# A fused two-block transformer kernel: the third and fourth tile of RWKV chunks move to the PSUM banks of the first two

## The chip, the cores and the metric

The kernel is one program on one core of a Trainium2 chip. TensorE multiplies matrices into PSUM, VectorE, ScalarE and GpSimd do the elementwise work (GpSimd not on PSUM), and SyncE issues the DMAs. PSUM has eight banks of 512 float32 per partition. The metric is the device time of one execution in microseconds; the median of three runs of the kernel before is 2945.6 us (2943.43 to 2950.13).

## The reference

Two blocks over 512 tokens of width 1024, each of depth 2. The first block (sliding-window attention, forgetting attention, mLSTM and a feed-forward net) is not touched. Each layer of the second block is

```python
h = x @ w_in
sb_cols, mla_cols, rwkv_cols = jnp.split(h, [SB_COLS, SB_COLS + MLA_COLS], axis=-1)
o_sb = ...      # stick-breaking attention, 4 heads
o_mla = mla_mixer(mla_cols, ...)    # softmax attention, 4 heads, causal
o_rwkv = rwkv7_mixer(rwkv_cols, ...)
mix = jnp.concatenate([o_sb, o_mla, o_rwkv], axis=-1) @ w_o
x = layer_norm(DEEPNORM_ALPHA * x + mix, ln1_g, ln1_b)
...             # feed-forward with a causal convolution, second layer norm
```

and the part that the change concerns is the RWKV-7 recurrence with its group norm and gate:

```python
def step(state, inp):
    r_t, w_t, k_t, v_t, kk_t, a_t = inp
    sa = jnp.einsum('bhvk,bhk->bhv', state, -kk_t)
    state = (state * w_t[:, :, None, :] + sa[..., None] * (kk_t * a_t)[:, :, None, :]
             + v_t[..., None] * k_t[:, :, None, :])
    return state, jnp.einsum('bhvk,bhk->bhv', state, r_t)
_, ys = lax.scan(step, init, ...)
y = ((y - mu_y) * lax.rsqrt(var_y + RWKV_GN_EPS)) * gn_g + gn_b
y = (y + bonus) * g
```

## The kernel before

The four layers run one after another. Most of each is dense products of 128x512 float32r with weights split in a high and a low part. Between the input products and the output product of a layer lies its mixer; between two fences (all four engines wait for each other) the mixer's work is laid out as Python generators, one per piece and engine, and `turns` lets each generator emit instructions up to its next `yield`, round after round. Each engine has its own in-order queue, so the rounds fix the order on every engine, and semaphores do the rest. `flags` and the gates (`gates_of`, `gates_post`) say in which round a generator may begin.

In a mixer of the second block the generators are `latent` (MLA's inputs), `stick` (stick-breaking attention), `strand(2)` and `strand(3)` (the MLA attention units, four each, largest first, the last of them for query block n = 0), `features` (RWKV's per-token inputs), `prep(t)` for tiles t = 0 to 3, `scan`, `post(t)` and `joint`.

A tile is 128 tokens, which is two chunks of 64. `prep(t)` turns the recurrence within its chunks into matrices: products of 64x64 in pairs of quadrants (`pairs`), masks, then the inverse of a triangular matrix by five levels (`lev`; each level is one product `q` with a copy by ScalarE, then two products with subtractions by VectorE, and a mask by GpSimd), then the products that give the transition and the input of each chunk. `scan` carries the state over the chunks: six steps of 8 products and one addition on VectorE. `post(t)` adds the carried state, and on VectorE, ScalarE and GpSimd does the group norm, the bonus and the gate, with the product by `g2` on TensorE. `joint` begins the output product.

Before, `prep(t)` uses the PSUM banks 2t and 2t+1. The MLA strands own banks 4 to 7, so tiles 2 and 3 wait for flags `("at", 2)` and `("at", 3)`, set when a strand's last unit is written, and begin together. `scan` uses bank 0; `post(0)` and `post(1)` use banks 1, 2 and 3, `post(2)` and `post(3)` the banks of their tiles. Lines of the profile: L570 is the helper for a matmul (any `mm`), L573 a transpose, L1134 and L1184 the products of `prep` after the levels, L771 and L764 the scores and masks of attention, L1380 a `tensor_tensor` of VectorE, L2170 an activation of ScalarE, L2742 a `tensor_tensor` of GpSimd. LN, R, SC and HA are tiles in SBUF in which the pieces of tiles 0 to 3 lie (tiles 0 and 1 mostly in LN and R, tiles 2 and 3 in R and SC), RAW holds raw weights and the buffers of the MLA units, SM small statistics.

Of the kernel before, what the change touches and what calls it, by code (L numbers as in the profile page):

```python
# [274 lines left out]
def program(nc, ap):  # L275
# [3 lines left out]
    with ctx:  # L279
# [245 lines left out]
        def gates_of(t):  # L525

            return {"feat"} if t < 2 else {"feat", ("at", 2), ("at", 3)}

        def gates_post(t):
            return {("states", t | 1), ("at", 2), ("at", 3)}  # L530

# [30 lines left out]
        def tensor(pe):  # L562
# [246 lines left out]
            def strand(i, units, lag=0):  # L809
                for _ in range(lag):  # L810
                    yield
                for u in units:
                    while u.fq is not None and "fox" not in flags:
                        yield
                    while u.fq is None and u.sink is None and "mla" not in flags:
                        yield
                    yield from attend(i, u)
                flags["at", i] = True
# [288 lines left out]
            def prep(l, t):  # L1107
                b0, b1 = 2 * t, 2 * t + 1
# [33 lines left out]
                if t >= 2:  # L1142
                    pe.wait_ge(s.at_y[t], n["at", t])
# [46 lines left out]
            def scan(l):  # L1190

                for t in range(4):
                    while ("ready", t) not in flags:
                        yield
                    pe.wait_ge(s.pr_a[t], 11 * l + 11)
                    pe.wait_ge(s.pr_g[t], 7 * l + 6)
                    for ch in range(2):
                        i = 2 * t + ch
                        if 0 < i < 7:
                            if i > 1:  # L1200
                                pe.wait_ge(s.sc_k, 6 * l + i - 1)
                            Z0 = rk["XN"][(i - 1) // 2][:, 256 * ((i - 1) % 2):256 * ((i - 1) % 2) + 256]
                            M = rk["XT"][t][:, 256 * ch:256 * ch + 256]
                            for c in range(4):
                                for g in range(2):
                                    gs = slice(64 * g, 64 * g + 64)
                                    ins = mm(bank(0)[gs, c * 64:(c + 1) * 64], M[gs, c * 64:(c + 1) * 64],
                                             Z0[gs, c * 64:(c + 1) * 64])
                            ins.then_inc(s.sc_p, 1)
                            yield  # L1210
# [33 lines left out]
            def joint(l):  # L1244
# [4 lines left out]
                pe.wait_ge(s.sc_k, 6 * l + 6)  # L1249
                pe.wait_ge(s.po_z, 4 * l + 2)  # L1250
# [118 lines left out]
        def vector(v):  # L1369
# [262 lines left out]
            def strand(i, units, lag=0):  # L1632
                for _ in range(lag):
                    yield
                for u in units:
# [4 lines left out]
                    yield from attend(i, u)  # L1640
# [317 lines left out]
            def prep(l, t):  # L1958
                XT, XN, T1, PT, QM_ = (rk[x][t] for x in ("XT", "XN", "T1", "PT", "QT"))
                b0, b1 = 2 * t, 2 * t + 1  # L1960
# [35 lines left out]
            def scan(l):  # L1996
                for t in range(4):
                    while ("ready", t) not in flags:
                        yield
                    v.wait_ge(s.pr_a[t], 11 * l + 10)  # L2000
                    for ch in range(2):
                        i = 2 * t + ch
                        if 0 < i < 7:
                            Z1 = rk["XN"][t][:, 256 * ch:256 * ch + 256]
                            v.wait_ge(s.sc_p, 6 * l + i)
                            tt(Z1, Z1, bank(0, 256), ALU.add).then_inc(s.sc_k, 1)
# [4 lines left out]
            def post(l, t):  # L2011
# [12 lines left out]
                tt(yg[rr], hg[rr], pair_bank((2, 2, 4, 6)[t], 0)[rr], ALU.add).then_inc(s.po_a, 1)  # L2024
# [17 lines left out]
                tt(yf, yf, bank((1, 1, 4, 6)[t]), ALU.mult).then_inc(s.po_z, 1)  # L2042
# [114 lines left out]
        def scalar(a):  # L2157
# [197 lines left out]
            def strand(i, units, lag=0):  # L2355
                for _ in range(lag):
                    yield
                for u in units:
# [4 lines left out]
                    yield from attend(i, u)  # L2363
# [178 lines left out]
            def prep(l, t):  # L2542
                XN, T1, LT = (rk[x][t] for x in ("XN", "T1", "LT"))
                b0, b1 = 2 * t, 2 * t + 1
# [33 lines left out]
            def scan(l):  # L2578
                for t in range(4):
                    while ("ready", t) not in flags:  # L2580
# [152 lines left out]
        def gpsimd(g):  # L2733
# [77 lines left out]
            def strand(i):  # L2811
                while "mla" not in flags:
                    yield
                yield from idle(28, ("at", i))
# [47 lines left out]
            def scan(l):  # L2862
                for t in range(4):
                    while ("ready", t) not in flags:
# [213 lines left out]
```

## Time and profile before

| | us |
|---|---|
| median of 3 runs | 2945.6 |
| the profiled execution | 2942.48 |
| its span | 2940.5 |
| TensorE busy | 2806.0 (95%) |
| VectorE busy | 1444.5 (49%) |
| ScalarE busy | 987.5 (34%) |
| GpSimd busy | 170.7 (6%) |

The profiled execution took 2.0 us more than its span, and 3.1 us less than the median. The page gives averages; the two mixers of the second block are about 200 us each (from about 1500 and from about 2320 us), and within them a matmul of 64x64 takes the place of the dense one. A wait there is read from the timeline: a row in square brackets names how long the engine was idle and who released it. The granted clock of TensorE is given as a share of 2.4 GHz: 1.00 is that, 0.50 is 1.2 GHz.

### The profile page before, as it was taken

What the parts mean: (1) busy time and instruction counts of PE and PEld (TensorE: products, weight loads), DVE (VectorE), ACT (ScalarE), POOL (GpSimd) and SP (SyncE); (2) the same over time, 40 slices, a digit from 0 to 9 for tenths busy, and PEclk for the clock granted to TensorE, in tenths of its full rate; (3) what the DMA queues carried; (4) which work ended last, traced back from release to release, by engine and by line L of the source; (5) the groups of instructions that cost most, each with busy time, mean ns of one, the idle gap of its engine ahead of it and who ended that gap; (6) DMA issues with size and microseconds to landing.
All of it is one profiled execution on the core that took longest, in us unless ns stands there. A gap on an engine that the chain in (4) does not pass through costs nothing.

```text
span 2940.5 us, 45217 instructions
## 1 busy us (share of the span) xinstructions
PE 2806.0 (95%) x20028; PEld 2310.1 (79%) x20028; DVE 1444.5 (49%) x2266; ACT 987.5 (34%) x1490; POOL 170.7 (6%) x166
## 2 busy tenths in 40 slices
PE   8999999999999999999989799999999997899998
PEld 7877888878777888887758778888787587788887
DVE  4575434444465443433454574343634545753436
ACT  4343422232334333222352234232324432242422
POOL 0200000001100000000003300000000023100000
PEclk9998999999979999999989899999999998999999
DMA  5102222223003322221000123222121001132221
GB/s 197 43 1 96 86 100 98 89 75 113 15 1 113 111 90 100 101 92 50 23 1 3 46 99 129 100 87 101 62 89 41 1 3 46 73 120 105 91 101 58
DMA packets 31011, 216.83 MB, mean 74 GB/s; under 512 B 3680, under 2 KB 3936, under 8 KB 6368
## 3 DMA queue, kind: packets, MB, share of 16 engines
q1 hardware_dynamic: 30816, 213.94, 20.2%
q8 instruction: 158, 2.59, 0.4%
q14 instruction: 37, 0.30, 0.0%
HBM read 211.83 MB, written 2.10 MB: 73 GB/s over the span
## 4 chain that ended last, share of the span: by engine, by line
PE 88%; DVE 8%; ACT 2%; issue 1%; DMA 0%; PEld 0%; ACTq 0%; PEldq 0%; SPq 0%; DVEq 0%
PE PS L570 81%; PE PS L573 3%; PE PS L771 2%; DVE SC L1380 1%; DVE X L1388 1%; DVE R L1380 1%; DVE SM L1391 1%; PE PS L854 1%; PE PS L1134 1%; PE PS L1184 1%; DVE SM L1380 1%; DVE LN L1380 0%; PE PS L764 0%; ACT LN L2170 0%; ACT H L2170 0%
## 5 line engine op out<-in xcount | busy, mean ns | idle before, releaser
L570 PE MATMUL PS<-H,SPL 128*128 128x512 f32 (+1 forms) x4560 | 1051.2, 391 | 5.3 <-DVE H L1388 3.8
L570 PEld LDWEIGHTS PS<-H,SPL 128*128 128x128 f32 (+1 forms) x4560 | 849.3, 187 | 187.4 <-issue 6.8
L1380 DVE TENSOR_TENSOR SPL<-RAW,SPL 128x2048 fp32r<-128x2048 f32 (+3 forms) x192 | 429.6, 2239 | 674.5 <-ACT SPL L2170 672.4
L2170 ACT ACTIVATE SPL<-RAW 128x2048 fp32r<-128x2048 f32 (+3 forms) x192 | 358.1, 1869 | 778.5 <-PE PS L570 742.1
L570 PE MATMUL PS<-SPL,Uu 128*128 128x512 f32 x2592 | 589.8, 389 | 0.0
L570 PEld LDWEIGHTS PS<-SPL,Uu 128*128 128x128 f32 x2592 | 486.6, 188 | 100.9
L570 PE MATMUL PS<-SPL,H 128*128 128x512 f32 (+2 forms) x2016 | 431.8, 374 | 3.1 <-DVE SPL L1380 1.6
L570 PEld LDWEIGHTS PS<-SPL,H 128*128 128x128 f32 x2016 | 363.1, 189 | 70.0 <-DVE SPL L1380 2.1
L2170 ACT ACTIVATE R<-PS 128x512 f32<-128x512 f32 (+1 forms) x154 | 88.4, 584 | 192.3 <-PE PS L570 160.5
L1380 DVE TENSOR_TENSOR R<-R,PS 128x512 f32<-128x512 f32 (+1 forms) x98 | 64.7, 660 | 107.9 <-PE PS L570 92.5
L2170 ACT ACTIVATE Uu<-R 128x512 fp32r<-128x512 f32 x108 | 68.3, 632 | 141.4 <-DVE R L1380 141.4
L1380 DVE TENSOR_TENSOR Uu<-R,Uu 128x512 fp32r<-128x512 f32 x108 | 74.8, 692 | 80.1 <-ACT Uu L2170 80.1
L570 PE MATMUL PS<-R,SC 64*64 64x64 f32 (+1 forms) x1600 | 97.9, 249 | 1.9 <-ACT SC L2170 1.9
L570 PE MATMUL PS<-R 64*64 64x64 f32 (+2 forms) x1824 | 75.1, 234 | 22.9 <-DVE R L1380 9.3
L570 PEld LDWEIGHTS PS<-R,SC 64*64 64x64 f32 (+1 forms) x1600 | 91.4, 164 | 6.2 <-ACT SC L2170 3.2
L570 PEld LDWEIGHTS PS<-R 64*64 64x64 f32 (+1 forms) x1824 | 62.5, 142 | 36.5 <-issue 19.0
L1388 DVE SCALAR_TENSOR_TENSOR X<-PS,SM,X 128x512 f32<-128x512 f32 x64 | 47.9, 749 | 70.5 <-PE PS L570 70.5
L2742 POOL TENSOR_TENSOR HA<-HA,CST 128x64 f32<-128x64 f32 x16 | 8.5, 564 | 1241.2 <-ACT HA L2170 1241.2
L1388 DVE SCALAR_TENSOR_TENSOR R<-SM,PSM,R 128x512 f32<-128x512 f32 x88 | 66.0, 751 | 15.0 <-ACT R L2169 13.5
L2170 ACT ACTIVATE R<-R 128x512 f32<-128x512 f32 (+3 forms) x58 | 41.5, 719 | 76.8 <-DVE R L1388 72.5
L1380 DVE TENSOR_TENSOR R<-R 128x512 f32<-128x512 f32 (+1 forms) x84 | 55.4, 668 | 15.9 <-ACT R L2170 15.7
L1380 DVE TENSOR_TENSOR LN<-LN,PS 128x512 f32<-128x512 f32 (+3 forms) x62 | 35.5, 573 | 55.6 <-PE PS L570 55.6
(239 smaller groups left out, 2530.1 us busy)
## 6 DMA issues: line engine op xcount, KB each, us to landing
RAW<-in_wA SPq DMA_DIRECT2D x84, 1024.0 KB, 4.8
RAW<-in_wB SPq DMA_DIRECT2D x84, 1024.0 KB, 4.8
RAW<-in_wAo SPq DMA_DIRECT2D x8, 1024.0 KB, 5.0
RAW<-in_wBo SPq DMA_DIRECT2D x8, 1024.0 KB, 4.9
LN<-in_ln SPq DMA_DIRECT2D x4, 1024.0 KB, 5.8
P<-in_pB SPq DMA_DIRECT2D x2, 1920.0 KB, 8.3
RAW<-in_wBm SPq DMA_DIRECT2D x4, 704.0 KB, 4.0
X<-in_x SPq DMA_DIRECT2D x4, 512.0 KB, 5.1
```

The lines of the kernel that those rows point to most:

```text
L570: return pe.matmul(out, l_, r_, start=start, stop=stop)
L573: return pe.transpose(out, i, C("ident"))
L771: ins = pe.matmul(ps[:, h, :], l_, r_, start=u.sink is None, stop=u.sink is not None, skip_group_check=True)
L854: ins = pe.matmul(bank(6 + i // 4)[:, (i % 4) * 128:(i % 4 + 1) * 128], src[:, th:th + 1].to_broadcast([128, 128]), C("ident"), start=Fals ...
L1134: ins = pe.matmul(bank(b0 + ch)[64 * g:64 * g + 64, o + c * 64:o + (c + 1) * 64], lq(q, rr), rq(q, rr), start=(n_ == 0), stop=(n_ == len(o ...
L1184: ins = pe.matmul(bank(b0)[rr, hq(q):hq(q) + 64], lq(q, rr), rq(q, rr), start=(n_ == 0), stop=(n_ == 1), skip_group_check=True)
L1380: return v.tensor_tensor(out, a, b, o)
L1388: return v.scalar_tensor_tensor(out=out, in0=a, scalar=sc, in1=b, op0=o0, op1=o1)
L1391: return v.tensor_reduce(out=out, in_=a, op=o, axis=AX.X)
L2170: return a.activation(out, in_, f, scale=scale)
L2742: return g.tensor_tensor(out, a, b, o)
```

## The change

Tiles 2 and 3 take the banks of tiles 0 and 1 (`prep_banks`: 0 and 1 for even t, 2 and 3 for odd t). They no longer wait for the end of the strands but for a new flag `late`, set when the last unit of a strand has emitted its first piece: tile 2 besides for `("ready", 0)`, tile 3 for `("states", 1)`, and on TensorE for the last copy out of those banks (`pr_a`), tile 3 also for the third step of the scan. The scan uses bank 2 up to its third step and bank 0 from then on, and its first step waits for tile 1 to be ready, where it had waited for tile 0. The group norms (`post`) use the MLA units' banks: 4 and 5 for tiles 0 and 2, 6 and 7 for tiles 1 and 3; so `post(0)` and `post(1)` wait for the strands' last output (`at_y`), `post(2)` and `post(3)` for the gates of tiles 0 and 1 (`po_z`). No arithmetic is added or removed: every engine emits as many instructions as before.

```diff
         def gates_of(t):
-            return {"feat"} if t < 2 else {"feat", ("at", 2), ("at", 3)}
+            if t < 2:
+                return {"feat"}
+            return {"feat", ("late", 2), ("late", 3), ("ready", 0) if t == 2 else ("states", 1)}
...
+        def prep_banks(t):
+            return 2 * (t % 2), 2 * (t % 2) + 1
+
+        def post_bank(t):
+            return 4 + 2 * (t % 2)
+
+        def scan_bank(i):
+            return 2 if i <= 3 else 0
...
             def strand(i, units, lag=0):
-                    yield from attend(i, u)
+                    for _ in attend(i, u):
+                        yield
+                        if u is units[-1]:
+                            flags["late", i] = True
                 flags["at", i] = True
...
             def prep(l, t):
-                b0, b1 = 2 * t, 2 * t + 1
+                b0, b1 = prep_banks(t)
...
                 if t >= 2:
-                    pe.wait_ge(s.at_y[t], n["at", t])
+                    pe.wait_ge(s.pr_a[t - 2], 11 * l + 11)
+                if t == 3:
+                    pe.wait_ge(s.sc_k, 6 * l + 3)
...
             def scan(l):
                 for t in range(4):
-                    while ("ready", t) not in flags:
+                    while ("ready", max(t, 1)) not in flags:
                         yield
-                    pe.wait_ge(s.pr_a[t], 11 * l + 11)
+                    pe.wait_ge(s.pr_a[max(t, 1)], 11 * l + 11)
...
-                                    ins = mm(bank(0)[gs, c * 64:(c + 1) * 64], M[gs, c * 64:(c + 1) * 64],
+                                    ins = mm(bank(scan_bank(i))[gs, c * 64:(c + 1) * 64], M[gs, c * 64:(c + 1) * 64],
...
             def post(l, t):
-                b = (2, 2, 4, 6)[t]
+                b = post_bank(t)
                 pe.wait_ge(s.pr_g[t], 7 * l + 7)
-                pe.wait_ge(s.pr_a[b // 2], 11 * l + 11)
-                if t == 1:
-                    pe.wait_ge(s.po_a, 4 * l + 1)
+                if t < 2:
+                    pe.wait_ge(s.at_y[2 + t], n["at", 2 + t])
+                else:
+                    pe.wait_ge(s.po_z, 4 * l + t - 1)
...
-                if t == 1:
-                    pe.wait_ge(s.po_z, 4 * l + 1)
-                elif t:
-                    pe.wait_ge(s.po_a, 4 * l + t + 1)
-                mm(bank((1, 1, 4, 6)[t]), GD[:, t * 128:(t + 1) * 128], par(PB, P, "g2")).then_inc(s.po_g, 1)
+                pe.wait_ge(s.po_a, 4 * l + t + 1)
+                mm(bank(b), GD[:, t * 128:(t + 1) * 128], par(PB, P, "g2")).then_inc(s.po_g, 1)
...
             def joint(l):
                 pe.wait_ge(s.sc_k, 6 * l + 6)
+                pe.wait_ge(s.pr_a[2], 11 * l + 11)
+                pe.wait_ge(s.pr_a[3], 11 * l + 11)
                 pe.wait_ge(s.po_z, 4 * l + 2)
```

The same gates and bank functions go into the generators of VectorE, ScalarE and GpSimd.

TensorE, at the end of the first two tiles of the first mixer. The rows begin with the last mask of the scores of the last MLA units (L764). Of these the one with LN alone and x8 is a step of the scan, `CST,RAW` and `SC,RAW` are the transposes and the outputs of the MLA units. Before:

```order
L764 MATMUL PS<-MASKS 128x128
L570 MATMUL PS<-LN 64x64 x8
L570 MATMUL PS<-R,LN 64x64 x8
L573 MATMUL PS<-CST,RAW 128x128 x4
L570 MATMUL PS<-SC,RAW 128x64 x4
L570 MATMUL PS<-SC 64x64 x64
L570 MATMUL PS<-LN 64x64 x9
```

In the last of these rows the first `post` begins. Now (lines are 12 to 20 higher, L582 is the helper that was L570, L776 the one that was L764):

```order
L776 MATMUL PS<-MASKS 128x128
L582 MATMUL PS<-SC 64x64 x32
L582 MATMUL PS<-LN 64x64 x8
L582 MATMUL PS<-SC,R 64x64 x16
L582 MATMUL PS<-R,SC 64x64 x16
L582 MATMUL PS<-R,LN 64x64 x8
L582 MATMUL PS<-R 64x64 x16
L585 MATMUL PS<-CST,RAW 128x128 x4
L582 MATMUL PS<-HA,R 64x64 x16
L582 MATMUL PS<-R,SC 64x64 x16
L582 MATMUL PS<-SC 64x64 x32
L582 MATMUL PS<-SC,RAW 128x64 x4
```

The first products of tile 2 (`SC` x32) now stand before the second step of the scan, and the pieces of tile 2, one after another, between the scan and the last pieces of the MLA units; tile 3 begins (`SC` x32, second time) after the first level product of tile 2. `post(0)`, which stood right behind the first products of tiles 2 and 3, comes seven rows further down.

ScalarE, from the exponentials' neighbours in that stretch on; `RAW<-PS` is a copy for an MLA unit, `LN<-SC` the squares of the group norms of tiles 0 and 1, `SM<-SM` their roots, every `R<-PS` a copy of a tile of `prep`. Before:

```order
L2170 ACTIVATE RAW<-PS 128x256 x2
L2170 ACTIVATE R<-PS 128x512 x2
L2170 ACTIVATE LN<-SC 128x512 x2
L2170 ACTIVATE SM<-SM 128x8 x4
L2170 ACTIVATE R<-PS 128x2x4x64
L2170 ACTIVATE R<-PS 128x512
L2170 ACTIVATE R<-PS 128x2x4x64
L2170 ACTIVATE R<-PS 128x512
L2170 ACTIVATE Uu<-RAW 128x2048
```

Now:

```order
L2190 ACTIVATE RAW<-PS 128x256 x2
L2190 ACTIVATE R<-PS 128x2x4x64
L2190 ACTIVATE R<-PS 128x512 x3
L2190 ACTIVATE R<-PS 128x2x4x64
L2190 ACTIVATE R<-PS 128x512
L2190 ACTIVATE LN<-SC 128x512 x2
L2190 ACTIVATE R<-PS 128x512
L2190 ACTIVATE SM<-SM 128x8 x4
L2190 ACTIVATE R<-PS 128x512 x3
L2190 ACTIVATE Uu<-RAW 128x2048
```

Before, the squares and roots stood between the first copies of tiles 2 and 3; now two levels of tile 2 and the start of tile 3 are ahead of the squares, a level copy (of tile 2, level 2) stands between squares and roots, and other level copies behind.

## Rows read from the trace of the kernel before

**Rows 1.** Windows: length; busy us (count) PE, PEld, DVE, ACT, POOL; clock; DMA; GB/s.
```profile
1612.80:1697.30 84.50, 64.18 (x2035) 59.49 (x2031) 43.44 (x78) 19.90 (x40) 32.35 (x25) 0.88 0.11 40
2431.10:2511.30 80.20, 61.81 (x2035) 57.45 (x2032) 43.91 (x78) 19.90 (x40) 31.82 (x25) 0.89 0.12 43
```

**Rows 2.** Waits view, TensorE, first mixer: waiter, releaser, total us, times, longest.
```profile
PE PS L570 <- DVE SC L1380: 9.3, 5, 4.0
PE PS L570 <- DVE R L1380: 6.6, 5, 4.6
PE PS L570 <- issue: 1.8, 1, 1.8
PE PS L1134 <- issue: 1.8, 2, 1.3
```

**Rows 3.** Waits view, TensorE, second mixer.
```profile
PE PS L1134 <- issue: 1.4, 1, 1.4
```

**Rows 4.** Timeline, TensorE, first mixer: start, duration, line, tiles [idle before].
```profile
1612.79 0.63 PE L570 MATMUL PS<-LN 64*64 64x64 f32 x16
...
1618.03 1.34 PE L570 MATMUL PS<-SC,RAW 128*128 128x64 f32 x8
1619.31 3.55 PE L570 MATMUL PS<-SC 64*64 64x64 f32 x128
...
1630.02 1.13 PE L570 MATMUL PS<-SC,R 64*64 64x64 f32 x32 [4.58 <-DVE R L1380]
...
1642.16 1.97 PE L570 MATMUL PS<-HA,R 64*64 64x64 f32 x32 [3.99 <-DVE SC L1380]
...
1651.00 3.95 PE L570 MATMUL PS<-R 64*64 64x64 f32 x128
1654.79 2.10 PE L570 MATMUL PS<-R,SC 64*64 64x64 f32 x64
1656.72 3.90 PE L570 MATMUL PS<-R 64*64 64x64 f32 x128
```

**Rows 5.** Timeline, TensorE, second mixer.
```profile
2437.57 2.10 PE L570 MATMUL PS<-SC 64*64 64x64 f32 x128
```

**Rows 6.** Timeline, VectorE, first mixer.
```profile
1613.54 0.42 DVE L1380 TENSOR_TENSOR LN<-LN,PS 128x256 f32<-128x256 f32 x1 [3.59 <-PE PS L570]
...
1623.37 0.42 DVE L2023 COPY SC<-R 64x512 f32<-64x512 f32 x1 [3.66 <-PE PS L570]
...
1629.18 1.41 DVE L1380 TENSOR_TENSOR R<-PS,CST 128x512 f32<-128x512 f32 x2
...
1631.35 0.17 DVE L1385 TENSOR_SCALAR SM<-SM 128x8 f32<-128x8 f32 x1
...
1632.14 1.26 DVE L1385 TENSOR_SCALAR SM<-SM 128x8 f32<-128x8 f32 x1
...
1636.91 0.35 DVE L1380 TENSOR_TENSOR SM<-SM 128x8 f32<-128x8 f32 x2
...
1641.41 1.29 DVE L1380 TENSOR_TENSOR SC<-PS,CST 128x512 f32<-128x512 f32 x2
...
1652.20 0.69 DVE L1380 TENSOR_TENSOR R<-R,PS 128x512 f32<-128x512 f32 x1 [0.33 <-PE PS L570]
...
1655.60 2.29 DVE L1380 TENSOR_TENSOR L<-RAW,Uu 128x2048 fp32r<-128x2048 f32 x1
```

**Rows 7.** Timeline, ScalarE, first mixer.
```profile
1613.01 0.60 ACT L2170 ACTIVATE R<-PS 128x512 f32<-128x512 f32 x1 [1.27 <-PE PS L1184]
...
1655.93 0.60 ACT L2170 ACTIVATE R<-PS 128x512 f32<-128x512 f32 x1 [2.12 <-PE PS L570]
```

**Rows 8.** Timeline, GpSimd, first mixer.
```profile
1632.10 3.02 POOL L2742 TENSOR_TENSOR SC<-R,CST 128x512 f32<-128x512 f32 x2 [4.08 <-PE PS L570]
```

**Rows 9.** Windows view, TensorE alone: length, busy us (count), clock, DMA share, GB/s.
```profile
1608.00:1618.00 10.00, 8.53 (x240) 1.00 0.01 3
1642.00:1646.00 4.00, 3.84 (x72) 0.50 0.01 4
```

More of the change, by code:

```diff
@@ L1639, in strand @@
                         yield
-                    yield from attend(i, u)
+                    for _ in attend(i, u):
+                        yield
+                        if u is units[-1]:
+                            flags["late", i] = True
                     yield
@@ L1959, in prep @@
                 XT, XN, T1, PT, QM_ = (rk[x][t] for x in ("XT", "XN", "T1", "PT", "QT"))
-                b0, b1 = 2 * t, 2 * t + 1
+                b0, b1 = prep_banks(t)
                 while not flags.keys() >= gates_of(t):
@@ L1997, in scan @@
                 for t in range(4):
-                    while ("ready", t) not in flags:
+                    while ("ready", max(t, 1)) not in flags:
                         yield
@@ L2005, in scan @@
                             v.wait_ge(s.sc_p, 6 * l + i)
-                            tt(Z1, Z1, bank(0, 256), ALU.add).then_inc(s.sc_k, 1)
+                            tt(Z1, Z1, bank(scan_bank(i), 256), ALU.add).then_inc(s.sc_k, 1)
                             yield
@@ L2023, in post @@
                     v.tensor_copy(yf[0:64], rk["LT"][t][0:64])
-                tt(yg[rr], hg[rr], pair_bank((2, 2, 4, 6)[t], 0)[rr], ALU.add).then_inc(s.po_a, 1)
+                tt(yg[rr], hg[rr], pair_bank(post_bank(t), 0)[rr], ALU.add).then_inc(s.po_a, 1)
                 v.wait_ge(s.po_a, 4 * l + t + 1)
@@ L2041, in post @@
                 v.wait_ge(s.po_g, 4 * l + t + 1)
-                tt(yf, yf, bank((1, 1, 4, 6)[t]), ALU.mult).then_inc(s.po_z, 1)
+                tt(yf, yf, bank(post_bank(t)), ALU.mult).then_inc(s.po_z, 1)
                 yield
@@ L2362, in strand @@
                         yield
-                    yield from attend(i, u)
+                    for _ in attend(i, u):
+                        yield
+                        if u is units[-1]:
+                            flags["late", i] = True
                     yield
@@ L2543, in prep @@
                 XN, T1, LT = (rk[x][t] for x in ("XN", "T1", "LT"))
-                b0, b1 = 2 * t, 2 * t + 1
+                b0, b1 = prep_banks(t)
                 W, U = of_tile(KKv, t), of_tile(kF, t)
@@ L2579, in scan @@
                 for t in range(4):
-                    while ("ready", t) not in flags:
+                    while ("ready", max(t, 1)) not in flags:
                         yield
@@ L2813, in strand @@
                     yield
-                yield from idle(28, ("at", i))
+                yield from idle(22, ("late", i))
+                yield from idle(6, ("at", i))
             def features(l):
@@ L2863, in scan @@
                 for t in range(4):
-                    while ("ready", t) not in flags:
+                    while ("ready", max(t, 1)) not in flags:
                         yield
```

## The prediction

> **What bounds the kernel now.** I read the busy shares first: TensorE is busy 95% of the span, VectorE 49%. Outside the two mixers of the second block TensorE hardly stops, and the change touches nothing there, so the whole answer lies in two stretches, from the scan's first step to the transposes of the output product. The windows view gives their lengths and what TensorE did in them: 84.5 us with 64.2 busy, and 80.2 us with 61.8 busy, at a mean clock of 0.88 and 0.89 [rows 1]. The waits view names who ended the idle time: VectorE, with 9.3 and 6.6 us in the first stretch; 1.8 and 1.8 us (1.4 in the second stretch) carry the name issue, in which TensorE waited for nothing that the profile shows [rows 2, 3]. The timelines say where: between the first and the second products of tiles 2 and 3 lie 4.58 us, ahead of their first level 3.99 us [rows 4]. In both gaps VectorE works without a pause on the group norms of tiles 0 and 1: it begins with them at 1623.37 and frees tile 2's first mask only at 1629.18, and after that come the masks and roots until 1641.41 [rows 6]. So now the start of tiles 2 and 3 and the group norms of tiles 0 and 1 stand in one VectorE queue, with TensorE nearly idle beside them. The clock is the second cost: it was 1.00 from 1608 to 1618 and 0.50 in 1642 to 1646, right behind the long gap [rows 9]. The same 64 pair products took 3.55 us in the first mixer and 2.10 in the second, where the clock had not fallen [rows 4, 5]. A level product of 16 matmuls took 1.97 us at the low clock, where six of them, from 1651.00 to 1656.72, take 0.95 each at the full one [rows 4].
>
> **The sum's first term, work.** No instruction is added or removed, so TensorE's work stays. Of the 64.2 us in the first stretch I take off what the low clock added: 1.5 for the first 64 pair products (3.55 less 2.10), as much for those from 1630.02, 2.0 for the four level products from 1642.16, each 0.95 at full clock, and 0.7 for scan steps and the like between them; that is 5.7. A row before a gap also ends later than the next could have been issued, by 0.16 (the four level products at 1651.00 show 3.95, and the next starts 3.79 after them); with a dozen gaps 1.9. Left are 56.6 us of work at full clock [rows 1, 4, 5].
>
> **The second term, the new gaps.** I walk the new order on each engine with handoffs from the rows. VectorE starts 1.20 us after the start of the level product that it waits for (1651.00, 1652.20), which is 0.25 behind its last issue; ScalarE 1.14 (1654.79, 1655.93); a copy takes 0.60, and TensorE goes on 0.19 behind it (1656.72). VectorE's operations on 128x512 take 0.69 alone and 0.60 in a row (1.29 for two), a scan addition 0.42 [rows 4, 6, 7].
> - The scan's first step now waits for tile 1's last copy, which starts at 1613.01 and takes 0.60, where the step started at 1612.79: gap 0.9 [rows 4, 7]. The scores of the last MLA units stand behind it.
> - Tile 2 starts alone. Behind its first products stand the copy by ScalarE, then in VectorE's queue two small operations and the mask: 2.3 us, with one scan step (0.57) beside it: gap 1.7. Its third product waits for the scan's addition (0.2 and 0.42) and three masks (1.9) behind that: gap 2.6. The next mask leaves 0.4. Together 4.7.
> - Tile 3 joins. Twice TensorE waits for both subtractions of a level of tile 2 and a mask of tile 3 (0.95 and 0.65 behind the last product): 1.6 each; once for MLA outputs and three masks less two products: 0.7. Together 3.9.
> - The group norms of tiles 0 and 1. Their VectorE part up to the mean takes 5.8 us (1623.37 to 1629.18) [rows 6]. In ScalarE's queue tile 2's copy of level 2 now stands behind both squares, so it ends 0.65 and 0.6 and 0.2 later: 7.3 us from `post(0)`. Beside it TensorE has `post(1)`, a level product of tile 2 and two of tile 3, 3.3 us: gap 4.0. No such wait was there before, when the squares stood between whole tiles.
> - Roots, scale and gain of both (1636.91 to 1641.41, 4.5), bonus and gate (2.8) and four subtractions (2.4) are 9.7 us of VectorE, against 7.5 of TensorE: gap 2.2; the split of a weight (2.29) in the same queue [rows 6] gives 0.6 more.
> - The tail. Tile 3 runs two levels behind tile 2, so its last three products have only scan steps beside them. The waits are 0.8, 0.1, 0.4, 1.2, 0.9 and 0.9, each an addition (0.2 and 0.69) or a copy (0.25 and 0.60), or both, less what runs beside it: 4.3. Against this, two of the three last scan steps no longer stand alone in a chain of 1.3 us each; that is in the walk.
>
> Sum of gaps 20.6, where the first stretch has 84.5 less 64.2, that is 20.3, and 1.9 of tails. So the gaps don't shrink: the long ones are cut up. With 56.6 of work and 0.3 for the last addition the stretch is 77.5 us at full clock, 7.0 less than 84.5 and 2.7 less than 80.2. The difference is the low clock that is gone, and the waits named issue (3.6 and 1.4), which the walk leaves out. I take half of these to come back in the open, since gaps in the same place cover the rest: 2.5. Gain at full clock 7.0 + 2.7 - 2.5 = 7.2 us.
>
> **The third term, the clock.** I know no row for how it behaves with gaps of 1.7 and 2.6 us among short products. Below it costs nothing. The near row is that of 1608 to 1618: busy 8.5 of 10 us, and at once a fall (the next products ran at half) [rows 9, 4]. Tile 2's start has less work than that, so I expect a fall there, and a low clock until the gap of 2.6 is over and some products have run: half the price for 2 level products, 0.95 each, and 0.4 and 0.8 for the pair products of tiles 2 and 3: 3.1 us a mixer. Above, it stays low until the MLA outputs, 4.7, and falls again in the gap of 4.0, 2.0 more (two products). I take 3.1, twice 6.2.
>
> Sum: -7.2 + 6.2 = -1.0 us. The profiled execution, 2942.5, becomes 2941.5; the median lies 3.1 above it, so the forecast is 2944.6 us, where a difference under 0.2% (5.9 us) can't be told from none.
>
> Moved past other queues: SyncE's load of raw weights waits for the last MLA output, which comes at about 1632 instead of 1619.4 [rows 4]. It is needed at the split, by my walk at 1659.5, 27 us later. It costs nothing, with 20 us to spare over a load.
>
> **A rule weighed.** VectorE's scalar operation on 128x8 at 1632.14 took 1.26 us, where the same operation had taken 0.17 at 1631.35, and two operations of GpSimd beside it took 3.02 [rows 6, 8]. In the new order most of the norm's operations stand beside GpSimd's bonus and masks. The Trainium skill (SBUF — State Buffer, "Who interferes with whom") says that only the port pair which the two engines share makes engines wait, and that one of them holds it for a whole instruction; the trace agrees that something of that size is lost. That makes a rival below. It also has a rule against gaps (TensorE: Matmul & The Clock Gate, "HAM oscillation — how this bites in real kernels"): gaps in TensorE's work bring the clock down, which the rows of 1642 show.
>
> **The rivals.**
> - *The clock stays up.* The longest new gap is 4.0 us, the two old ones 4.6 and 4.0, with hardly any work between; the long gaps are where the rows show the fall. For it: the second mixer kept full clock through the same MLA pieces. Then the gain is 7.2, up to 9.7 if all waits named issue hide: 2938.4 to 2935.9. Faster.
> - *The clock stays down.* Short gaps never let it rise: 4.7 and 2.0 in each mixer, 13.4 in all, less 7.2: 6.2 slower, 2951.8. It decides from the place where the clock has not risen by the time of tile 3's first products. Against it: in 1642 to 1646 four level products in a row were enough to bring it back by 1651.
> - *VectorE and GpSimd in each other's way.* If one GpSimd operation of 1.5 us (3.02 for two) holds up the norm's chain, about 1.1 us each (1.26 less the 0.17 of the same operation at 1631.35), at four meetings a mixer (its bonus has four operations), that is 8.8; less 1.0: 7.8 slower, 2953.4. Against it: before, no more than two meetings cost the chain anything.
> - *The change doesn't do what it says:* tiles 2 and 3 begin no earlier. The order speaks against it; the time would be 2945.6.
>
> **Chances.** Forecast and the last rival 0.45, both within 0.2%. Clock up 0.30. Clock down 0.17, the port 0.08. So faster 0.30, same 0.45, slower 0.25. The range goes from 2935 (the first rival's best) to 2955 (a little above the two slow ones, which may add up in part); the forecast's own range is 2939 to 2951.
>
> **What would show it.** Right: the first product of tile 2 stands about 3 us behind the start of the scan; between `post(1)` and tile 2's level 2 TensorE waits about 4 us for ScalarE, behind the squares; the waits for VectorE remain near 16 us a mixer but none is over 3; both stretches are 74 to 84 us long. Wrong: if the stretches are shorter with the same low clock, the walk has too many waits; if the clock falls nowhere, the third term fails; if VectorE's small operations take over 1 us in the norms, the port is the cause.

## The result and the profile after

The changed kernel takes 2957.0 us (median of 11 runs, 2949.9 to 2968.7); the kernel before took 2945.6 us beside it (11 runs, 2937.3 to 2955.1). The ratio is 1.0035, 95% interval 1.002 to 1.005: slower, by some 11 us. The forecast was 2944.6 us with a range from 2935 to 2955. The ratio with its interval is the measure here and below; the ratio of two medians can differ from it by up to 0.0009. Measured again later, on the same chip as experiments 5 to 8, the ratio was 1.0039 (1.0025 to 1.0054).

The windows view of the profiled execution (its own time 2960.6 us, span 2958.6), for the same two stretches as [rows 1], from the wait of the scan's first step to the first transpose of the output product:

```profile
1618.09:1705.67 87.58, 64.79 (x2029) 60.45 (x2029) 47.20 (x78) 19.68 (x40) 31.97 (x26) 0.90 0.11 39
2439.63:2527.98 88.35, 66.92 (x2029) 62.51 (x2029) 45.86 (x78) 19.78 (x40) 32.00 (x26) 0.87 0.11 39
```

Both stretches grew: 84.5 to 87.6 us and 80.2 to 88.4, together 164.7 to 175.9, which is 11.2 us. That is close to the difference of the medians, 11.4. (The profiled executions differ by 18; the rest lies in code that the change doesn't touch, 5 us of it before 1500 us. Such code moves by itself: the part between the two stretches took 734.0 us here and 740.3 in the second execution below.) TensorE's busy time rose from 126.0 to 131.7 us for the same instructions, its idle time from 38.7 to 44.2. A second execution of the same kernel gave 84.71 and 88.10 us, 172.8 together: 128.8 busy, 44.0 idle. So the growth against the kernel before is 5.5 and 5.3 us of idle time, and 5.7 and 2.8 us of busy time; between the two executions of one kernel only the busy time differs. Of the kernel before there is one profile.

The waits of TensorE in the first stretch (waiter, releaser, total us, times, longest), which answer to [rows 2]:

```profile
PE PS L582 <- DVE R L1397: 7.7, 5, 2.7
PE PS L582 <- ACT R L2190: 7.2, 3, 5.8
PE PS L582 <- DVE SC L1397: 4.8, 4, 2.7
```

In place of two waits of 4 us and more for VectorE there is one of 5.8 for ScalarE and a row of 1 to 3 us. The timeline of TensorE in the first mixer (start, duration, line, tiles, idle before), beside [rows 4]:

```profile
1618.79 0.68 PE L582 MATMUL PS<-LN 64*64 64x64 f32 x16 [0.70 <-ACT R L2190]
...
1620.88 1.16 PE L582 MATMUL PS<-SC 64*64 64x64 f32 x64
...
1624.88 0.69 PE L582 MATMUL PS<-SC,R 64*64 64x64 f32 x32 [2.38 <-DVE R L1397]
...
1629.20 0.69 PE L582 MATMUL PS<-R 64*64 64x64 f32 x32 [2.71 <-DVE SC L1397]
...
1646.56 1.15 PE L582 MATMUL PS<-HA,R 64*64 64x64 f32 x32 [1.38 <-DVE SC L1397]
...
1658.38 3.62 PE L582 MATMUL PS<-R 64*64 64x64 f32 x64 [5.76 <-ACT R L2190]
...
1667.66 2.08 PE L582 MATMUL PS<-R 64*64 64x64 f32 x64
1670.63 1.15 PE L582 MATMUL PS<-R,SC 64*64 64x64 f32 x32 [0.89 <-DVE R L1397]
1674.48 1.18 PE L582 MATMUL PS<-R,SC 64*64 64x64 f32 x32 [2.70 <-DVE R L1397]
1675.46 4.51 PE L582 MATMUL PS<-R 64*64 64x64 f32 x96
...
1681.82 2.91 PE L582 MATMUL PS<-R 64*64 64x64 f32 x94
...
1697.85 0.69 PE L1149 MATMUL PS<-SC 64*64 64x64 f32 x32 [0.99 <-ACT R L2190]
1699.36 0.48 PE L1201 MATMUL PS<-R,SC 64*64 64x64 f32 x4 [0.81 <-DVE R L1397]
1699.63 0.42 PE L1201 MATMUL PS<-HA,SC 64*64 64x64 f32 x4
```

A matmul leaves two records in these views, so x64 is 32 products. The gaps stand where the prediction put them. The row to stop at is 1658.38: behind the longest gap 32 products take 3.62 us, where 32 of the same kind take 2.08 us at 1667.66. Behind the gap of 2.70 us 48 products take 4.51 us, where 47 take 2.91 at 1681.82. The same is seen in the tail, where tile 3's last products run alone behind gaps of under 1 us. Two windows lie in the first and the last of these places, and a third in tile 2's start in the second mixer (clock: third number from the end):

```profile
1655.10:1661.70 6.60, 3.32 (x62) 3.32 (x64) 5.42 (x10) 1.95 (x6) 1.33 (x2) 0.50 0.01 2
1699.50:1702.70 3.20, 3.20 (x62) 3.20 (x64) 0.00 (x0) 0.00 (x0) 3.12 (x3) 0.50 0.00 0
```
```profile
2447.00:2457.00 10.00, 7.62 (x165) 6.98 (x164) 3.05 (x7) 1.50 (x5) 1.26 (x1) 0.50 0.01 3
```

In the second execution the tail of the first mixer has the same gaps (0.99 and 0.81 us), and the clock stays up; its rows of four records take 0.28 us instead of 0.42:

```profile
1699.63 0.28 PE L1201 MATMUL PS<-HA,SC 64*64 64x64 f32 x4
```

In the second mixer of the first execution the longest gap is shorter, and the clock is down behind it as well:

```profile
2481.18 3.54 PE L582 MATMUL PS<-R 64*64 64x64 f32 x64 [4.65 <-ACT R L2190]
```

Ahead of the long gap VectorE has the norms of tiles 0 and 1; its timeline, and GpSimd's beside it:

```profile
1649.16 1.12 DVE L2043 COPY SC<-R 64x512 f32<-64x512 f32 x1 [2.66 <-PE PS L582]
...
1651.75 0.81 DVE L1401 TENSOR_SCALAR SM<-SM 128x8 f32<-128x8 f32 x1
1652.60 1.48 DVE L1397 TENSOR_TENSOR SC<-SC,SM 128x512 f32<-128x512 f32 x1
...
1655.56 0.90 DVE L1401 TENSOR_SCALAR SM<-SM 128x8 f32<-128x8 f32 x1
1656.49 0.69 DVE L1397 TENSOR_TENSOR SC<-SC,SM 128x512 f32<-128x512 f32 x1
```
```profile
1651.27 1.27 POOL L2765 TENSOR_TENSOR HA<-HA,P 128x512 f32<-128x512 f32 x1
1652.50 1.04 POOL L2765 TENSOR_TENSOR HA<-HA,SM 128x512 f32<-128x512 f32 x1
1653.61 1.59 POOL L2765 TENSOR_TENSOR HA<-HA,P 128x512 f32<-128x512 f32 x1
```

From 1649.16 to 1657.18 (the end of the last row, 1656.49 and 0.69) are 8.0 us, where the walk had 5.8. ScalarE's square of tile 1 waits for the end of it, and the copy that frees TensorE is next in its queue:

```profile
1654.12 0.63 ACT L2190 ACTIVATE LN<-SC 128x512 f32<-128x512 f32 x1 [4.83 <-DVE SC L1397]
1657.21 0.63 ACT L2190 ACTIVATE LN<-SC 128x512 f32<-128x512 f32 x1 [2.47 <-DVE SC L1397]
1657.75 0.58 ACT L2190 ACTIVATE R<-PS 128x512 f32<-128x512 f32 x1
```

### The profile page after: what moved, and what is told of

Its sections match the earlier page's. It is cut to its first block, busy times and chain, and to the rows that moved or that the text cites. A ratio compares the mean times of both kernels' runs of the same rounds, so it can differ in the third digit from the quotient of the medians.

```text
span 2958.6 us, 45215 instructions
## 1 busy us (share of the span) xinstructions
PE 2819.2 (95%) x20028; PEld 2321.9 (78%) x20028; DVE 1450.7 (49%) x2266; ACT 987.6 (33%) x1490; POOL 167.5 (6%) x166
## 4 chain that ended last, share of the span: by engine, by line
PE 88%; DVE 8%; ACT 2%; issue 1%; PEld 0%; ACTq 0%; PEldq 0%; DMA 0%; DVEq 0%; SPq 0%
PE PS L582 80%; PE PS L585 3%; PE PS L783 2%; DVE SC L1397 1%; DVE R L1397 1%; DVE X L1405 1%; DVE SM L1408 1%; DVE SM L1397 1%; PE PS L1201 1%; PE PS L1149 1%; PE PS L869 1%; DVE LN L1397 0%; PE PS L776 0%; ACT LN L2190 0%; ACT R L2190 0%
## 5 line engine op out<-in xcount | busy, mean ns | idle before, releaser
L582 PE MATMUL PS<-H,SPL 128*128 128x512 f32 (+1 forms) x4560 | 1052.4, 391 | 5.0 <-DVE H L1405 3.6
L582 PEld LDWEIGHTS PS<-H,SPL 128*128 128x128 f32 (+1 forms) x4560 | 850.2, 187 | 187.5 <-issue 6.5
L582 PE MATMUL PS<-SPL,Uu 128*128 128x512 f32 x2592 | 589.8, 389 | 0.0
L582 PEld LDWEIGHTS PS<-SPL,Uu 128*128 128x128 f32 x2592 | 486.5, 188 | 101.0
L582 PE MATMUL PS<-SPL,H 128*128 128x512 f32 (+2 forms) x2016 | 431.6, 374 | 3.1 <-DVE SPL L1397 1.6
L582 PEld LDWEIGHTS PS<-SPL,H 128*128 128x128 f32 x2016 | 362.9, 189 | 70.0 <-DVE SPL L1397 2.1
L582 PE MATMUL PS<-R 64*64 64x64 f32 (+2 forms) x1824 | 82.4, 249 | 31.4 <-ACT R L2190 12.4
L582 PE MATMUL PS<-R,SC 64*64 64x64 f32 (+1 forms) x1600 | 101.7, 249 | 9.1 <-DVE R L1397 7.2
L582 PEld LDWEIGHTS PS<-R,SC 64*64 64x64 f32 (+1 forms) x1600 | 94.3, 164 | 14.0 <-DVE R L1397 7.7
L582 PEld LDWEIGHTS PS<-R 64*64 64x64 f32 (+1 forms) x1824 | 69.4, 156 | 45.2 <-issue 15.5
```

Source lines behind the costliest of these rows:

```text
L582: return pe.matmul(out, l_, r_, start=start, stop=stop)
```

## The experiments

Each was timed in five rounds beside the kernel before, on one chip for the experiments of a group. Ratios are to the kernel before, from twelve executions of each experiment (six in experiment 6). "Stretches" are the two of [rows 1], added up, of one profiled execution; before they are 164.7 us. One execution can lie well off its kernel's median, so the ratio decides and the stretches only show where the time went.

### 1 to 4: the parts of the change, one at a time

**1, new banks alone.** All banks as in the change, but tiles 2 and 3 start when they did before.
```diff
-            return {"feat", ("late", 2), ("late", 3), ("ready", 0) if t == 2 else ("states", 1)}
+            return {"feat", ("at", 2), ("at", 3)}
```


> The new banks alone: tiles 2 and 3 wait again for the end of both MLA strands and begin together; group norms, scan and copies keep the banks of the changed kernel. If the early start is what costs (its order puts tile 2 alone, then the norms into the levels), the time goes back to that of the kernel before: ratio 1.000, stretch from the scan to the last additions 80 to 84 us in each mixer, 83 and 79 before, 85.3 and 86.0 in the changed one. If the banks cost (the wait of the scan's first step for tile 1's copy, post(0) and post(1) in the MLA banks), it stays near 1.003; the 0.9 us of that first wait, twice 0.9, remains in either case.

Measured: 2948.8 us, ratio 0.9998 (0.9986 to 1.0011); stretches 81.7 and 80.3, 162.0 together. The banks and the scan's later first step cost nothing that can be measured.

**2, tiles 2 and 3 together.** Both start at the new, early point, but neither ahead of the other.
```diff
-            return {"feat", ("late", 2), ("late", 3), ("ready", 0) if t == 2 else ("states", 1)}
+            return {"feat", ("late", 2), ("late", 3), ("states", 1)}
```


> Early start kept (beside the last MLA units), but tile 2 waits like tile 3 for the scan's third step, so both begin together. Theory S (the stagger costs: gaps of 2.4 and 2.7 us while tile 2 is alone, and tile 3's last products alone in the tail): 3 to 5 us less per mixer than the changed kernel, so about the time before or up to 4 us under it. Theory P (GpSimd and VectorE block each other in the group norms): the norms of tiles 0 and 1 still take about 8 us up to the mean and the time changes by less than 2 us a mixer from the changed kernel's. Theory N (the norms stand inside the levels instead of ahead of them): as P, no gain, the long gap only sits behind level 0.

Measured: 2943.7 us, ratio 0.9985 (0.9971 to 0.9999); stretches 161.0. Against the changed kernel's 1.0035 that is 0.005, some 15 us, more than theory S had (3 to 5 a mixer). So what loses is that tile 2 runs two levels ahead of tile 3. This version gives up most of the early start with it: tiles 2 and 3 begin 6.1 us behind the start of the stretch, where tile 2 began at 2.8 and tile 3 at 15.6 in the changed kernel, and both at 6.5 in the kernel before. What is left of it is that they begin ahead of the MLA units' last outputs and not behind them.

**3, GpSimd's bonus ahead of the norms.** GpSimd does its part of tiles 0 and 1 as soon as they are prepared, and so not beside VectorE's norms.
```diff
-                while not flags.keys() >= gates_post(t):
+                while not (("ready", t) in flags if t < 2 else flags.keys() >= gates_post(t)):
```


> The changed kernel, but GpSimd computes the bonus of tiles 0 and 1 (four operations of 1.04 to 1.27 us) as soon as the tile is ready, in its idle time beside the scan, not beside the group norms. Theory P: the VectorE chain from post(0)'s copy to post(1)'s difference shrinks from 8.0 to 6 us, TensorE's wait for ScalarE from 5.8 to about 4, 2 to 4 us less per mixer, 0.15 to 0.25% in all. Theories S and N: nothing changes within 0.1%, the small operations of VectorE keep their 0.8 to 1.5 us.

Measured: 2957.8 us, ratio 1.0036 (1.002 to 1.0052): no gain. Yet the profile shows what the port theory (P) says. VectorE's operations of the norms are short again, and the gap for ScalarE falls from 5.76 to 3.83 us:

```profile
1651.31 0.17 DVE L1401 TENSOR_SCALAR SM<-SM 128x8 f32<-128x8 f32 x1
1651.52 0.69 DVE L1397 TENSOR_TENSOR SC<-SC,SM 128x512 f32<-128x512 f32 x1
...
1653.68 0.17 DVE L1401 TENSOR_SCALAR SM<-SM 128x8 f32<-128x8 f32 x1
```
```profile
1655.78 3.68 PE L582 MATMUL PS<-R 64*64 64x64 f32 x64 [3.83 <-ACT R L2190]
```

The clock falls behind the gap of 3.83 us as it did behind 5.76 (3.68 us for 32 products). The stretches of this one execution were 168.7 us, 4 to 7 less than the changed kernel's, and their idle time 41.0 against 44. But this execution took 2953.9 us, 4 under the median of its set: six of the twelve lie at 2947.8 to 2954.1 with a mean clock of 0.964 to 0.967, six at 2961.4 to 2967.6 with 0.960 to 0.963. The two profiles of the changed kernel lie 4 and 6 us above theirs. So part of the difference in the stretches is the choice of the execution. Over the 12 runs the mean clock was 0.9633, against 0.9646 and 0.9637 in the two sets of the changed kernel; whether the lower clock is what ate the shorter waits was not settled.

**4, ScalarE's squares a round later**, so that tile 2's copy stands ahead of them.
```diff
             def post(l, t):
...
+                if t < 2:
+                    yield
                 a.wait_ge(s.po_m, 4 * l + t + 1)
                 act(rk["XT"][t], YB[:, t, 512:1024], ACT.Square).then_inc(s.n_sq, 1)
...
-                yield
+                if t >= 2:
+                    yield
```


> The changed kernel, but ScalarE emits the squares of the norms of tiles 0 and 1 one round later, behind the level copy that had stood behind them. Theory Q (ScalarE's queue makes the 5.8 us gap): the gap goes, 4 to 5 us less per mixer. Theory N (VectorE is what ends the wait, its chain of 8 us stands ahead of tile 3's subtractions): TensorE issues two more level products (1.9 us) and then waits for VectorE instead, 1.9 us less per mixer at the most, with a new wait of 3 to 4 us ended by VectorE.

Measured: 2954.0 us, ratio 1.0015 (1.0004 to 1.0026); stretches 168.7. The gap of 5.76 us becomes two, and both wait for VectorE now:

```profile
1660.87 1.97 PE L582 MATMUL PS<-R,SC 64*64 64x64 f32 x32 [3.79 <-DVE R L1397]
1663.66 1.97 PE L582 MATMUL PS<-R,SC 64*64 64x64 f32 x32 [0.82 <-DVE R L1397]
```

The squares' place in ScalarE's queue is worth about 0.002, 6 us of the 11, in this kernel. The clock falls behind this gap too (1.97 us for a row that takes 1.15 at full clock, 1670.63 of the changed kernel).

### 5 to 8: the clock, and combinations

**5, the changed kernel once more**, without an edit.

> The changed kernel once more, without an edit, beside the kernel before on the same chip as the next three. All theories: 1.0035 times the kernel before, within 1.002 to 1.005. It is the yardstick for the three others, and its profile shows how much the two stretches (85.3 and 86.0 us from the scan's first addition to tile 2's output product) move from one execution to the next.

Measured: 2959.3 us, ratio 1.0039 (1.0025 to 1.0054); stretches 172.8.

**6, products in the gaps.** TensorE gets products that nobody reads; only this is added.
```diff
+            def fill(k, b=7):
+                for _ in range(k):
+                    mm(bank(b)[0:64, 256:320], GD[0:64, 0:64], GD[0:64, 64:128])
...
                 for lev in range(5):
+                    fill({(3, 2): 8, (2, 4): 28}.get((t, lev), 0))
                     if lev:
...
+                    fill(72 if (t, lev) == (3, 0) else 0, 1)
                     pe.wait_ge(s.pr_a[t], 11 * l + 3 + lev)
...
+                fill(10 if t == 3 else 0)
                 pe.wait_ge(s.pr_a[t], 11 * l + 10)
...
+                fill(10 if t == 3 else 0)
                 pe.wait_ge(s.pr_v[t], 10 * l + 10)
```


> The changed kernel with extra products of 64x64 on TensorE whose results nobody reads, put ahead of waits of each mixer: 72 (about 4.4 us) into the gap of 5.8 us, 28 into that of 2.7, 8 into that of 0.9, and 10 each into the two of 1.0 and 0.8 in the tail. Theory clock: the low clock behind these gaps is what the forecast undersized; with TensorE busy the clock stays up behind 1655 us and in the tail, 10 to 13 us of low clock go in each mixer, worth half of that, so 5 to 6 us a mixer: 10 us faster than the changed kernel, no slower than the kernel before (2947). Rival waits: the chains of VectorE and ScalarE set the end and a low clock falls into their shadow; then nothing is gained, or 1 to 3 us are lost where a filling outlasts its gap: 2957 to 2960.

Measured: 2962.7 us, ratio 1.0051 (1.0031 to 1.0071), slower than either theory had it. As a test of the clock it was spoilt: one extra product took 0.11 us, and the 72 (some 8 us) outlasted their gap, as the first row shows, in which they stand between products of tile 2 and tile 3 without a pause. But the clock stayed up (0.98 and 0.96 in the two stretches):

```profile
1652.43 12.23 PE L582 MATMUL PS<-R 64*64 64x64 f32 x271
```
```profile
1620.20:1708.11 87.91, 74.14 (x2284) 70.28 (x2285) 46.56 (x78) 19.79 (x40) 31.13 (x26) 0.98 0.11 39
2442.32:2529.49 87.17, 75.06 (x2286) 71.28 (x2285) 45.75 (x78) 19.68 (x40) 30.84 (x26) 0.96 0.11 40
```

**7, together, and squares later** (edits 2 and 4).

> Two edits that were each tried alone: tiles 2 and 3 begin together (0.9985 of the kernel before), and ScalarE does the squares of tiles 0 and 1 a round later, behind the copy (worth 0.002 on the changed kernel). If the two costs are separate: 0.9965, 2939 us. If both act on the same wait (the norms' chain holds up the start of level 2, whichever copy is late): 0.9985 as with the first alone, 2944.

Measured: 2951.0 us, ratio 1.0007 (0.9996 to 1.0019); stretches 161.7. Neither expectation held: the edit that gained 0.002 on the changed kernel gains nothing here, and if anything costs as much. With the tiles together the first wait behind the norms is for VectorE (4.10 us), so a copy that comes earlier frees nobody; and a later wait for VectorE takes 3.59 us at 1672.74, where experiment 10 has 2.29 at the same place.

**8, together, squares later, bonus earlier** (edits 2, 4 and 3).

> The kernel with tiles 2 and 3 together and the squares later, and besides GpSimd begins the bonus of tiles 0 and 1 as soon as their preparation is over, so that it does not stand beside VectorE's norms. Theory port: the chain from the first difference to the mean falls from 7.3 us to 5.8 in each mixer, 3 us faster than the kernel without it. Rival: the chain is shorter, but GpSimd's masks of tiles 2 and 3 come later and VectorE or TensorE waits for them: no difference, or 1 to 2 us slower.

Measured: 2944.7 us, ratio 0.9995 (0.9982 to 1.0008). It lies 0.0012 under experiment 7, about the 3 us of the port theory, but the intervals overlap, so neither side is shown.

### 9 to 12: the clock again, and versions faster than before

**9, the fillings in their right size.** As in 6, into bank 5, with other numbers:
```diff
+                    fill({(3, 2): 4, (2, 4): 13}.get((t, lev), 0))
...
+                    fill({(3, 0): 36}.get((t, lev), 0))
...
+                fill(4 if t == 3 else 0)
...
+                fill(4 if t == 3 else 0)
```


> The changed kernel with extra products again, now sized by the profile of the first such kernel, where one of them took 0.11 us and not the 0.06 assumed, so that they outlasted the gaps by some 6 us a mixer: 36 (4.0 us) in the gap of 5.8 and 4.7 us, 13 (1.4) in that of 2.7, 4 each in three short ones. Theory clock: the low clock behind these gaps goes as it did in the first such kernel (3.4 and 6.8 us of it in the two stretches, where the changed kernel has 17 and 22), and now nothing is paid for it: the two stretches are 79 to 81 us, the time is 7 to 10 us under the changed kernel's, 2948 to 2951. Rival waits: the clock rises and the stretches stay at 83 to 86, the time at 2957.

Measured: 2952.3 us, ratio 1.0005 (0.9991 to 1.0019). The windows of the two stretches:

```profile
1611.65:1695.62 83.97, 67.22 (x2151) 62.80 (x2150) 46.80 (x78) 19.68 (x40) 30.91 (x26) 0.98 0.11 41
2429.93:2513.90 83.97, 69.00 (x2151) 64.35 (x2151) 45.70 (x78) 19.79 (x40) 31.01 (x26) 0.94 0.12 41
```

and its timeline in the places that were slow:

```profile
1644.17 6.23 PE L582 MATMUL PS<-R 64*64 64x64 f32 x136
1651.70 2.08 PE L582 MATMUL PS<-R 64*64 64x64 f32 x64 [1.31 <-ACT R L2198]
...
1691.02 0.28 PE L1209 MATMUL PS<-HA,SC 64*64 64x64 f32 x4
```

The 32 products behind the long gap take 2.08 us instead of 3.62, a row of four records in the tail 0.28 instead of 0.42. In the first row 72 of the 136 records are 36 extra products, 4.2 of the 6.2 us, so one takes 0.12 us, and the 61 of a mixer some 7. (Of the kernel's own, 32 take 2.08 us, 0.06 each. They alternate between quadrants, and the extra ones all lie in the same one; whether that is why they take twice as long was not tried.) Without these 14.3 us TensorE is busy 121.9 us, against 131.7 and 128.8; idle time and fillings together are 46.0 us, against 44.2 and 44.0. So no wait got shorter, the work got shorter: the stretches fall to 167.9 us, above the 158 to 162 that I had expected, and the ratio from 1.0037 (mean of the two measurements) to 1.0005, some 9 us, with an uncertainty of some 5. The profiled execution lies 5 us under its median; but the mean clock of all twelve is 0.9687, against 0.9646 and 0.9637. That is the low clock's price in the changed kernel, or most of it, since in the early gaps of the stretch, where no bank was free for fillings, some low clock is left. It is not the same as the clock's share of the 11 us: the kernel before had low clock too, and with fillings it was not run.

**10, tiles 2 and 3 together, once more** (edit 2).

> Tiles 2 and 3 together, without any other edit, once more beside the kernel before on the same chip as the next two. If it is a version faster than the kernel before, its ratio is under 1 again: 0.9985, 0.997 to 1.000. If the first measurement was chance, it is 1.000.

Measured: 2945.6 us, ratio 0.9983 (0.9968 to 0.9999), as expected; the row of each stretch, and the start of the tiles and the waits behind the norms in the first:

```profile
1618.48:1698.92 80.44, 63.56 (x2030) 59.10 (x2029) 44.67 (x78) 19.57 (x40) 32.31 (x26) 0.92 0.13 42
2433.44:2512.03 78.59, 62.33 (x2029) 57.84 (x2029) 44.70 (x78) 19.56 (x40) 32.27 (x26) 0.93 0.12 43
```
```profile
1624.56 2.10 PE L582 MATMUL PS<-SC 64*64 64x64 f32 x128
...
1650.45 3.68 PE L582 MATMUL PS<-R,SC 64*64 64x64 f32 x64 [4.17 <-DVE R L1397]
1654.83 5.75 PE L582 MATMUL PS<-R 64*64 64x64 f32 x128 [0.70 <-ACT R L2190]
```

Idle time is 33.1 us here, against 44: what the stagger adds in waits. The norms' slow operations are in it as well.

**11, together, with fillings** (edit 2, and in the level loop):
```diff
+                    fill({(2, 1): 34, (2, 3): 14}.get((t, lev), 0))
```


> Tiles 2 and 3 together, with 34 extra products (3.7 us) in the gap of 4.4 us ahead of the level behind the group norms and 14 (1.5 us) in that of 2.3 us. Theory clock: of the 17 us of low clock in each stretch about 10 go, worth 3 to 5 us a mixer: 7 us under the kernel without them. Rival: the low clock there lies beside VectorE's chain, and TensorE only reaches the next wait earlier: no difference, or 1 us slower.

Measured: 2944.8 us, ratio 0.9983 (0.9968 to 0.9999): the same as without; the stretches are 163.2 us. The clock of the stretches rose to 0.96, and the fillings fitted their gaps (0.59 and 0.66 us of wait are left in the first mixer). But what the rows behind them gained ended in the next wait, for ScalarE, which was 0.70:

```profile
1655.60 5.21 PE L582 MATMUL PS<-R 64*64 64x64 f32 x128 [2.44 <-ACT R L2195]
```

That is the rival's mechanism.

**12, together, bonus earlier** (edits 2 and 3).

> Tiles 2 and 3 together, and GpSimd's bonus of tiles 0 and 1 moved ahead of the norms, the squares where the change has them. Theory port: the norms' chain to the mean falls from 7.3 to 5.5 us and the time by 2 to 4 us against the kernel without it, 2940. Rival: GpSimd's masks of tiles 2 and 3 come later (the wait ahead of the third products grows by over 1 us) and nothing is left: 2944.

Measured: 2942.2 us, ratio 0.9977 (0.996 to 0.9993): the lowest of all, and with experiments 2, 10 and 11 one of four whose whole interval lies under 1. The norms' chain is 5.5 us in place of 7.1, and the gap behind the norms 2.23 in place of 4.17:

```profile
1647.11 3.17 PE L582 MATMUL PS<-R,SC 64*64 64x64 f32 x64 [2.23 <-DVE R L1397]
1652.68 6.36 PE L582 MATMUL PS<-R 64*64 64x64 f32 x128 [2.40 <-ACT R L2190]
```

But the next wait, for ScalarE, grows from 0.70 to 2.40, and the 0.0006 between it and experiment 10 is within both intervals, so neither side is shown. What is sure is that this version beats both kernels: the kernel before by about 0.2%, the changed one by about 0.6%.

## Why the prediction was wrong

I forecast 163.7 us for the two stretches (twice 77.5 and 3.1, and 2.5 for the waits named issue); they took 175.9 and, in the second execution, 172.8. Split as the windows view splits it:

| us, both mixers | before | forecast | measured |
|---|---|---|---|
| work at full clock, with the tails of rows | 117.0 | 117.0 | 117.0 (taken as right) |
| low clock | 9.0 | 6.2 | 14.7 and 11.8 |
| TensorE idle | 38.7 | 40.5 | 44.2 and 44.0 |

(Tails: 1.9 us a mixer, which the walk counts as gap and the view as busy. The row of the low clock is busy time less 117.0, so it takes over any error of that number.)

- **The third term, the clock, failed.** It had one fall, in tile 2's start, for 3.1 us a mixer. That fall came, at 1631 us in the first mixer and for a whole 10 us (2447 to 2457) in the second. But behind it came more: in each mixer behind the gap of the norms (1655 to 1662 in the first) and behind that of 2.70 (1675 to 1679), and in three of the four mixers profiled in the tail (1699 to 1703). My "above" case named the second of them and priced it at 2.0; the fall behind the gap of 2.70 and the tail I never considered. The change cut long gaps into short ones and I took that for a gain of clock; by the same work and tails, the low clock cost 9.0 us before and 11.8 to 14.7 after. It did not hold for longer (by the windows' mean clock some 38 us of the two stretches before, 40 and 34 after), but more work ran in it. Experiment 9 shows that this costs time and is not only a companion of the waits: the clock held up by empty work gives back some 9 us with every wait in place. It doesn't make the clock the cause of 9 of the 11 us, for against the kernel before half of the growth or more is idle time (the table). The rival "the clock stays down" had the size of the term nearly right, 13.4 us, with other places (the clock rose again and fell anew); with 2951.8 us it lacked the longer gaps. The port rival's 2953.4 lies nearer by its number alone. The Trainium skill (TensorE: Matmul & The Clock Gate, "HAM oscillation — how this bites in real kernels") counts a penalty of half the throttled time; where TensorE is busy throughout, the rows come near it (3.62 us for 2.08, a penalty of 1.5 us). Over the whole stretches they do not: 40 us at the low clock cost 14.7, as part of it fell into gaps.
- **The second term, the gaps, was 4 us short**, for both mixers. The places were right, and so was the order of size. The gap of the norms was 4.0 in the walk and is 5.8 and 4.7; tile 2's start 1.7 and is 2.4; roots, scale, bonus and masks 2.2 and 0.6 and are 0.9 and 2.7; the tail 4.3 and is about 4. The excess at the norms is the third rival's mechanism, and the rule cited there (SBUF — State Buffer, "Who interferes with whom", of the Trainium skill) agrees with the rows: with GpSimd elsewhere the gap is 3.8, as walked (experiment 3). But its size was far off: 2 us a mixer where the rival had 4.4, and taking it away did not move the median. The sign that I had named for it, a small operation of over 1 us in the norms, did appear (1.27 us at 1663.06), so that sign was too weak.
- **"The difference is the low clock that is gone"** was the sentence that hid the error. I took the low clock out of both stretches (5.7 us in the first), got a gain of 7.2, and only then asked where the new order would be slow. The gain at full clock was real only in so far as the clock stayed full.
- **The tail's cause lies in the stagger**, which the walk treated as given. I counted 4.3 us of waits in the tail and 4.7 at the start for tile 2 alone, but compared them with the old long gaps as if one had to be traded for the other. Experiments 2 and 10 keep the banks and drop the stagger, and with it tile 2's head start: idle time falls by 11 us, and the kernel is some 15 us faster than the changed one (0.9984 against 1.0037).
- **Right:** work unchanged; tile 2's first product 2.1 us behind the start of the scan (forecast about 3); the scan's first wait (0.70 us, forecast 0.9); the wait for ScalarE behind the squares; waits for VectorE without one over 3 us, if 12.5 us in the first mixer and not 16; no cost by the weight load; the banks themselves free (experiment 1). The last sign, both stretches 74 to 84 us long, failed: 87.6 and 88.4.
- **Open:** why experiment 3 shows 2 us less of norms in each mixer and the same median; why the low clock lands now here and now there (stretch 1 was 87.6 and 84.7 us in two executions of one kernel, with equal idle time); and how the 11 us against the kernel before divide between waits and clock, for which the one profile before and the two after are too few.

## What to carry to other kernels

Price the clock last and on the whole new order: for every gap of the new timeline ask what runs behind it, and price those products at the low clock (3.62 us for 2.08 here), the short gaps of a thinly filled tail included. The low clock cost by the work that ran in it, not by how long it lasted. A head start for one of two equal chains leaves the other alone at the end; where each chain has waits that the other fills, start both together, even if one of them could begin earlier. An engine that serves two chains from one queue (here ScalarE, squares ahead of a copy) makes the second wait for the slowest input of the first.

## What the runs showed of the hardware

- The clock fell behind gaps of 5.76, 4.65, 3.83, 3.79 and 2.70 us, and in three of four mixers in a tail of gaps between 0.2 and 1.0 us; in the fourth, with the same gaps, it stayed at 1.00. In the first mixer 61 products of 0.12 us, put into the gaps, kept it up in these places.
- Empty products are no gain by themselves: they have to fit the gap. Taken for 0.06 us each where they were 0.11, they took as much as the clock gave (experiment 6), and in experiment 11 they fitted and still gave nothing, for the next wait grew.
- A VectorE operation on 128x8 takes 0.17 us alone and 0.81 to 1.27 beside GpSimd, one of 128x512 with both inputs in SBUF 1.48 instead of 0.69; the same operations were at 0.17 and 0.69 with GpSimd's work moved.
